# Attention interleaved with the SGU half of the input projection in an 8-core encoder layer

## The chip, the cores and the metric

One Trainium2 chip, all 8 cores. Each core runs the same program on its own tokens and nothing is exchanged between them. The metric is the device time in microseconds of the slowest core for one launch.

## What is computed

One layer of an encoder with two parallel halves, on 12 sequences of 2048 tokens, width 2048. Cut to what matters here (per sequence):

```python
h = x @ w_in                       # 2048 x 3584: q (8 heads) | k (2) | v (2) | u (1024) | gv (1024)
attn = window_attention(q, k, v)   # keys within 128 tokens, ALiBi penalty, a sink term per head
z = gelu(h[..., o2:]); u, gv = z[..., :1024], z[..., 1024:]
gv = layer_norm(gv)                # over its 1024 columns
sgu = u * (W_s @ gv + b_s)         # per chunk of 128 tokens, 8 groups of 128 columns
x = layer_norm(ALPHA * x + concat(attn, sgu) @ w_o)
x = layer_norm(ALPHA * x + (silu(x @ w_gate) * (x @ w_up)) @ w_down)   # inner width 5632
```

## The kernel before

**Tiles.** A core owns 3072 tokens, six tiles (t = 0 to 5) of 512 tokens, four blocks of 128 each. A halo block on either side gives the keys and values of the neighbours. Every tile goes through the same phases, in this order on TensorE:

- A: q (8 pieces of weights, L501), k (2 pieces, L516 and L518), v (2 pieces, L538), u (8 pieces, L553, Gelu at L558 into the upper half of `QU`), gv (8 pieces, L570). A gv piece holds two k-chunks times all 1024 columns, and its matmuls fill all eight banks of PSUM at once. Then two groups of two blocks go through Gelu (L581), `ln_group` (statistics L479 to L483, square root on ScalarE L488, reciprocal L490) and the normalization L590 to L595 into `gv`.
- C (`phase_C`): for each of the 4 blocks and 2 key heads (8 steps), and for each of 3 key blocks j: a score matmul (L610), VectorE adds the ALiBi penalty into `ein` (L618, four instructions of 128 columns), ScalarE takes the exp into `pT` (L635, L636 with a bias at the edges), and TensorE multiplies with V (L642) and with ones (L643, the denominator). After the third j VectorE adds the sink (L651), takes the reciprocal (L656) and writes the normalized product into the lower half of `xTm` (L659).
- D: the spatial gating matmuls (L670), on VectorE plus the bias (L680, which reads two banks as one operand `mx`) and times u (L682) into the upper half of `xTm`.
- E: w_o in two halves of 1024 columns (L716, all eight banks), the residual sum (L726), LayerNorm, transposes (L739) into `QU`, which then holds the normalized x1.
- F: the FFN in 11 groups: gate (L760) and up (L763), Silu (L769), product (L773, into `h1T`), down (L789), sum (L802). Between them the next tile's input is transposed (L448), from the staging buffer `xs`.

**Weights.** At the start the Pool queue converts all weights from f32 to bf16 in DRAM, 176 pieces of 512 KB (L372), in batches of eight that signal together. Each tile reads all 176 again, through a ring of ten slots, on the SP queue (L385). `done(i)` marks a piece as used and lets the piece ten further on be loaded; SP works in order. The residual input and the LayerNorm parameters of phase E (L697, L704) go over the same queue, at the point where phase E begins in the program.

**Order.** Each engine executes its own instructions in program order. `P.op` registers each operation with what it reads and writes, and a tracker derives the semaphore waits. It works with byte intervals, and keeps one record for each distinct interval (a set of ranges) of a tensor. A write looks at all records that overlap, takes their last writer and readers as dependencies, and then makes itself the last writer of each of these records. PSUM intervals are rounded to whole banks, and a read of PSUM is registered as a write. Records are never dropped:

```python
for r in list(recs.values()):
    if r is mine or _overlap(r, ivs, lo, hi):
        r.rs = []
        r.w = o
```

Of the kernel before, what the change touches and what calls it, by code (L numbers as in the profile page):

```python
# [6 lines left out]
F32 = mybir.dt.float32  # L7
# [224 lines left out]
def build(ntiles=NTILE, stop_after="F", dbg=None):  # L232
# [30 lines left out]
    with es:  # L263
        def sb(name, shape, dt):
# [12 lines left out]
        pT = sb("pT", [128, 3, 512], BF16)  # L277
# [20 lines left out]
              "nload": 0, "cid": 0, "done": -1, "lnr": 0}  # L298
# [195 lines left out]
        def phase_A(t, base):  # L494
# [52 lines left out]
            for m in range(8):  # L547
                pc = piece_ap(base + 12 + m)
                b = bank()

                def f(e, pc=pc, b=b):
                    for k in range(KC):
# [4 lines left out]
                done(base + 12 + m)  # L557
# [4 lines left out]
            for j in range(8):  # L562
                pc = piece_ap(base + 20 + j).rearrange("p (a b) -> p a b", b=1024)

                def f(e, pc=pc, j=j):
                    for kk in range(2):
                        k = 2 * j + kk
                        for b in range(NBLK):
                            for n in range(2):
                                ins = e.matmul(ps[:, b * 2 + n, :], lhsT=xTm[:, k, b * 128:(b + 1) * 128],  # L570
                                               rhs=pc[:, kk, n * 512:(n + 1) * 512],
                                               start=(k == 0), stop=(k == KC - 1))
                    return ins
                P.op("pe", f, reads=[pc, xTm[:]], writes=[ps[:, i, :] for i in range(8)])
                done(base + 20 + j)
            for b0 in range(0, NBLK, 2):
                zs = []
                for b in (b0, b0 + 1):
                    s = rot("tmp4", 2)
                    for n in range(2):  # L580
                        P.op("act", lambda e, s=s, b=b, n=n: e.activation(out=tmp4[:, s, n * 512:(n + 1) * 512],  # L581
                                                                         in_=ps[:, b * 2 + n, :],
                                                                         func=AF.Gelu_apprx_tanh),
                             reads=[ps[:, b * 2 + n, :]], writes=[tmp4[:, s, n * 512:(n + 1) * 512]])
                    zs.append(tmp4[:, s, :])
                mr = ln_group(zs, 1024)
                for i, b in enumerate((b0, b0 + 1)):
                    z = zs[i]
                    mean, rstd = mr[i]
                    P.op("dve", lambda e, z=z, mean=mean, rstd=rstd: e.tensor_scalar(  # L590
                        out=z, in0=z, scalar1=mean, scalar2=rstd, op0=ALU.subtract, op1=ALU.mult),
                        reads=[z, mean, rstd], writes=[z])
                    P.op("dve", lambda e, z=z: e.tensor_tensor(out=z, in0=z, in1=lnsg[:], op=ALU.mult),
                         reads=[z, lnsg[:]], writes=[z])
                    P.op("dve", lambda e, z=z, b=b: e.tensor_tensor(out=gv[:, b, :], in0=z, in1=lnsb[:], op=ALU.add),  # L595
                         reads=[z, lnsb[:]], writes=[gv[:, b, :]])
# [373 lines left out]
```

How the kernel before makes its waits and increments, by code:

```python
        def run(eng_name, e):  # L203
            seen = {}
            for o in streams[eng_name]:
                waits = {}
                for d in o.deps:
                    if d.dma_key is not None:
                        key, val = ("dma", d.dma_key), d.dma_val
                    else:
                        key, val = ("eng", d.eng), d.semval
                    if waits.get(key, 0) < val:
                        waits[key] = val
                for key, val in waits.items():
                    if seen.get(key, 0) < val:
                        e.wait_ge(sems[key], val)
                        seen[key] = val
                ins = o.fn(e)
                if o.dma_key is not None:
                    ins.then_inc(sems[("dma", o.dma_key)], 16)
                elif o.signal:
                    ins.then_inc(sems[("eng", eng_name)], 1)
            if eng_name == "sp":
                for key in self.final_keys:
                    e.wait_ge(sems[("dma", key)], self.final_dma[key])
```

## Time and profile before

| | us |
|---|---|
| median of 2 runs (lowest, highest) | 5885.69 (5881.29, 5890.09) |
| the profiled execution's own time | 5879.72 |
| its span, slowest core (core 2) | 5878.2 |
| spans of the 8 cores | 5844.5 to 5878.2 |
| TensorE busy | 4203.6 (72%) |
| VectorE busy | 1971.2 (34%) |
| ScalarE busy | 564.7 (10%) |

All cores have nearly the same span and a mean granted clock of 0.838 to 0.844 of full speed, so one core stands for all. The clock of TensorE has two levels here, 1.2 GHz (0.50) and 2.4 GHz (1.00); a mean between them tells how the time was divided. In a timeline row the bracket gives the idle time of the engine before it and what ended it. Rows of several instructions are merged ones.

### The profile page before, as it was taken

The page shows a single profiled execution, that of the slowest core. Times are in us where ns is not written, and L with a number is a line of the kernel's source. Part 1 is how long each engine was busy: PE and PEld are TensorE (multiplying, and loading weights), DVE is VectorE, ACT ScalarE, POOL GpSimd, SP SyncE. Part 2 cuts the span into 40 slices and gives each one's busy share as a digit, 9 for nine tenths or more (in the row PEclk, how much of TensorE's full clock was granted, in tenths as well). Part 3 has the DMA queues.
Part 4 walks back from the last instruction along what each step waited for, and adds up shares of the span by engine and source line. Part 5 has one row for each costly group of instructions (what it writes and reads, how often), then busy time and mean ns, then how long its engine had stood idle before and what let it go on. Part 6 is the DMA issues. An engine that isn't in the chain of part 4 may idle for free.

```text
span 5878.2 us, 50964 instructions; the slowest of 8 cores (5844.5 to 5878.2 us)
## 1 busy us (share of the span) xinstructions
PE 4203.6 (72%) x18691; PEld 1922.4 (33%) x19056; DVE 1971.2 (34%) x2954; ACT 564.7 (10%) x926; POOL 178.7 (3%) x204
## 2 busy tenths in 40 slices
PE   3527864558269998358998458998556998647996
PEld 2203422224034444124444123444223443313442
DVE  0053221113542323442234343334333235243335
ACT  1110000001100001101001101001101000101000
POOL 1111101100000000000000000000000000000000
PEclk7757987779579999579999678999768999868998
DMA  9999999994114444113444213444312444302443
GB/s 154 158 143 148 186 163 154 147 171 154 46 63 151 151 179 144 72 58 131 157 157 167 91 57 108 151 164 173 107 47 89 162 158 167 138 29 86 155 146 122
DMA packets 403139, 764.91 MB, mean 130 GB/s; under 512 B 239632, under 2 KB 241936, under 8 KB 392976
## 3 DMA queue, kind: packets, MB, share of 16 engines
q1 hardware_dynamic: 170640, 644.18, 31.9%
q0 software_dynamic: 232256, 117.45, 18.0%
q8 instruction: 157, 2.57, 0.2%
q14 instruction: 86, 0.70, 0.0%
HBM read 828.65 MB, written 117.44 MB: 161 GB/s over the span
## 4 chain that ended last, share of the span: by engine, by line
PE 57%; issue 21%; DVE 13%; ACT 3%; POOL 3%; DMA 1%; DVEq 0%; another core or an unknown queue 0%; ACTq 0%; SPq 0%; POOLq 0%
PE ps L760 13%; PE ps L789 13%; PE ps L763 13%; PE ps L716 5%; POOL wsc L372 3%; PE ps L553 3%; PE ps L570 2%; PE ps L501 2%; DVE sb_rden L656 2%; DVE sb_stat L479 2%; DVE sb_ein L618 2%; PE ps L642 1%; ACT sb_pT L635 1%; DVE sb_x L690 1%; DVE sb_x L692 1%
## 5 line engine op out<-in xcount | busy, mean ns | idle before, releaser
L760 PE MATMUL ps<-sb_QU,sb_ring 128*128 128x512 bf16 x4101 | 975.6, 390 | 214.1 <-DMA sb_ring<-wsc 200.8
L789 PE MATMUL ps<-sb_ring,sb_h1T 128*128 128x512 bf16 x4153 | 925.4, 380 | 57.3 <-DMA sb_ring<-wsc 52.9
L763 PE MATMUL ps<-sb_QU,sb_ring 128*128 128x512 bf16 x4155 | 950.8, 379 | 3.6
L773 DVE TENSOR_TENSOR sb_h1T<-sb_sg,ps 128x512 bf16<-128x512 f32 x264 | 181.6, 688 | 1904.0 <-ACT sb_sg L769 1904.0
L802 DVE TENSOR_TENSOR sb_x<-sb_x,ps 128x512 f32<-128x512 f32 x960 | 660.1, 688 | 410.4 <-PE ps L789 333.4
L760 PEld LDWEIGHTS ps<-sb_QU,sb_ring 128*128 128x128 bf16 x4224 | 421.5, 100 | 733.9 <-issue 261.1
L789 PEld LDWEIGHTS ps<-sb_ring,sb_h1T 128*128 128x128 bf16 x4224 | 400.7, 98 | 565.0 <-issue 111.3
L763 PEld LDWEIGHTS ps<-sb_QU,sb_ring 128*128 128x128 bf16 x4224 | 413.1, 98 | 498.6
L642 PE MATMUL ps<-sb_pT,sb_vv 128*128 128x512 bf16 x144 | 84.3, 585 | 593.3 <-ACT sb_pT L635 362.8
L769 ACT ACTIVATE sb_sg<-ps 128x512 f32<-128x512 f32 x264 | 157.8, 598 | 2657.0 <-PE ps L763 2656.9
L716 PE MATMUL ps<-sb_ring,sb_xTm 128*128 128x512 bf16 x1500 | 352.7, 397 | 82.9 <-DVE sb_xTm L682 45.4
L479 DVE BATCH_NORM_STATS2 sb_stat<-sb_tmp 128x6 f32<-128x512 f32 x48 | 30.8, 685 | 715.0 <-ACT sb_tmp L581 715.0
L618 DVE SCALAR_TENSOR_TENSOR sb_ein<-sb_distm,sb_nslope,ps 128x128 f32<-128x128 f32 x576 | 161.5, 344 | 261.3 <-PE ps L610 261.2
L642 PEld LDWEIGHTS ps<-sb_pT,sb_vv 128*128 128x128 bf16 x144 | 14.9, 104 | 710.1 <-issue 710.1
L716 PEld LDWEIGHTS ps<-sb_ring,sb_xTm 128*128 128x128 bf16 x1536 | 154.8, 101 | 279.5 <-issue 114.6
L739 PE MATMUL ps<-sb_ident,sb_x 128*128 128x128 f32 x384 | 98.7, 426 | 202.9 <-DVE sb_x L692 162.4
L501 PE MATMUL ps<-sb_xTm,sb_ring 128*128 128x512 bf16 x750 | 183.3, 403 | 75.1 <-ACT sb_QU L506 72.8
L448 PE MATMUL ps<-sb_ident,sb_xs 128*128 128x128 f32 x576 | 100.7, 310 | 166.7 <-DMA sb_xs<-xin 113.8
L553 PE MATMUL ps<-sb_xTm,sb_ring 128*128 128x512 bf16 x750 | 179.2, 397 | 51.8 <-DMA sb_ring<-wsc 27.6
L570 PE MATMUL ps<-sb_ring,sb_xTm 128*128 128x512 bf16 x750 | 169.3, 383 | 25.2 <-DMA sb_ring<-wsc 19.1
L726 DVE SCALAR_TENSOR_TENSOR sb_x<-sb_x,ps 128x512 f32<-128x512 f32 x96 | 62.8, 685 | 365.1 <-PE ps L716 360.0
L656 DVE RECIPROCAL sb_rden<-sb_rden 128x512 f32<-128x512 f32 x48 | 160.9, 3353 | 4.9
(65 smaller groups left out, 2286.4 us busy)
## 6 DMA issues: line engine op xcount, KB each, us to landing
sb_ring<-wsc SPq DMA_DIRECT2D x1056, 512.0 KB, 4.2
sb_xs<-xin SPq DMA_DIRECT2D x72, 512.0 KB, 4.7
sb_lnp<-ln SPq DMA_DIRECT2D x24, 1024.0 KB, 10.1
sb_x<-xin SPq DMA_DIRECT2D x24, 1024.0 KB, 15.2
yc<-sb_x POOLq DMA_DIRECT2D x24, 1024.0 KB, 7.0
wsc<-w_gate POOLq DMA_DIRECT2D x44, 512.0 KB, 57.4
wsc<-w_up POOLq DMA_DIRECT2D x44, 512.0 KB, 45.2
wsc<-w_down POOLq DMA_DIRECT2D x44, 512.0 KB, 34.7
```

Of the source, the lines that this page charges most:

```text
L372: P.op("pool", lambda e, dst=dst, src=src: e.dma_start(out=dst, in_=src), reads=[src], writes=[dst], dma_key=("conv", i0 // CONV_BATCH))
L501: ins = e.matmul(ps[:, b, :], lhsT=pc[:, k * 128:(k + 1) * 128], rhs=xTm[:, k, :], start=(k == 0), stop=(k == KC - 1))
L553: ins = e.matmul(ps[:, b, :], lhsT=pc[:, k * 128:(k + 1) * 128], rhs=xTm[:, k, :], start=(k == 0), stop=(k == KC - 1))
L570: ins = e.matmul(ps[:, b * 2 + n, :], lhsT=xTm[:, k, b * 128:(b + 1) * 128], rhs=pc[:, kk, n * 512:(n + 1) * 512], start=(k == 0), stop=(k ...
L618: ins = e.scalar_tensor_tensor(out=ein[:, es_, hh * 128:(hh + 1) * 128], in0=distm[:, j, :], scalar=nslope[:, h:h + 1], in1=ps[:, sbk, hh ...
L656: P.op("dve", lambda e, rs_=rs_: e.reciprocal(out=rden[:, rs_, :], in_=rden[:, rs_, :]), reads=[rden[:, rs_, :]], writes=[rden[:, rs_, :]])
L716: ins = e.matmul(ps[:, b * 2 + n, :], lhsT=xTm[:, k, b * 128:(b + 1) * 128], rhs=pc[:, kk, n * 512:(n + 1) * 512], start=(k == 0), stop=(k ...
L760: e.matmul(ps[:, bg, :], lhsT=pg[:, k * 128:(k + 1) * 128], rhs=QU[:, k, :], start=(k == 0), stop=(k == KC - 1))
L763: ins = e.matmul(ps[:, bu, :], lhsT=pu[:, k * 128:(k + 1) * 128], rhs=QU[:, k, :], start=(k == 0), stop=(k == KC - 1))
L773: P.op("dve", lambda e, s=s, bu=bu, dst=dst: e.tensor_tensor(out=dst, in0=sg[:, s, :], in1=ps[:, bu, :], op=ALU.mult), reads=[sg[:, s, :], ...
L789: ins = e.matmul(ps[:, b0 + n, :], lhsT=h1T[:, g % 2, kk, b * 128:(b + 1) * 128], rhs=pcs[kk][:, n * 512:(n + 1) * 512], start=(kk == 0), ...
L802: P.op("dve", lambda e, sl=sl, b0=b0, n=n: e.tensor_tensor(out=sl, in0=sl, in1=ps[:, b0 + n, :], op=ALU.add), reads=[sl, ps[:, b0 + n, :]] ...
```

## The change

Phases C and D and the u and gv parts of phase A become one phase, `phase_BCD`. Its 16 weight pieces are put between the steps of attention:

- The weight order changes: the 8 gv pieces come first and are cut otherwise (four k-chunks times 512 columns: n = 0, 1 outside, kq = 0 to 3 inside), the 8 u pieces behind them.
- The banks are divided: 0 to 3 for weight pieces (a gv piece writes all four, one for each block; u piece m writes bank m % 4), 4 and 5 in turn for scores, 6 and 7 for the product with V and the denominator.
- Step i (block i // 2, key head i % 2) issues two scores with their ein and exp, piece 2i, the third score, piece 2i + 1, and then, one step late, the V and ones matmuls and the normalization of step i - 1 (`attn_pv`). `pT` has six slots for that, and all three V matmuls come ahead of the three ones matmuls.
- The LayerNorm of gv is one group of four blocks, registered with piece 7. Its f32 buffers are `tmp4` for blocks 0 and 1 and the idle `h1T` for blocks 2 and 3.
- The attention result goes to `mixA`, which is the memory of `xs`, since `xTm` is still being read; w_o reads it from there (`mixT_kb`).
- Phase D follows at the end, with banks in pairs as before.

The diff, cut:

```diff
-        pT = sb("pT", [128, 3, 512], BF16)
+        pT = sb("pT", [128, 6, 512], BF16)
...
+        for n in range(2):
+            for kq in range(4):
+                pieces.append((win_r[:, 4 * kq:4 * kq + 4, 2560 + n * 512:2560 + (n + 1) * 512], 4, 512))
         for m in range(8):
             colpiece(win_r, 1536 + m * 128)
-        for j in range(8):
-            pieces.append((win_r[:, 2 * j:2 * j + 2, 2560:3584], 2, 1024))
...
+        def zg(b):
+            return tmp4[:, b, :] if b < 2 else zg_alias[:, b - 2, :]
+
+        mixA = xs[:].rearrange("p a b -> p (a b)").bitcast(BF16).rearrange("p (a b) -> p a b", b=512)
+
+        def mixT_kb(k, b):
+            if k < 8:
+                return mixA[:, k, b * 128:(b + 1) * 128]
+            return xTm[:, k, b * 128:(b + 1) * 128]
+
+        def inproj_piece(t, base, idx):
+            if idx < 8:
+                n, kq = idx // 4, idx % 4
+                pc = piece_ap(base + 12 + idx).rearrange("p (a b) -> p a b", b=512)
+
+                def f(e, pc=pc, kq=kq):
+                    for kk in range(4):
+                        k = 4 * kq + kk
+                        for b in range(NBLK):
+                            ins = e.matmul(ps[:, b, :], lhsT=xTm[:, k, b * 128:(b + 1) * 128], rhs=pc[:, kk, :],
+                                           start=(k == 0), stop=(k == KC - 1))
+                    return ins
+                P.op("pe", f, reads=[pc, xTm[:, 4 * kq:4 * kq + 4, :]], writes=[ps[:, i, :] for i in range(4)])
+                done(base + 12 + idx)
+                if kq == 3:
+                    for b in range(NBLK):
+                        P.op("act", lambda e, b=b, n=n: e.activation(out=zg(b)[:, n * 512:(n + 1) * 512],
+                                                                    in_=ps[:, b, :], func=AF.Gelu_apprx_tanh),
+                             reads=[ps[:, b, :]], writes=[zg(b)[:, n * 512:(n + 1) * 512]])
+                    if n == 1:
+                        zs = [zg(b) for b in range(NBLK)]
+                        mr = ln_group(zs, 1024)
...
+            else:
+                m = idx - 8
+                pc = piece_ap(base + 12 + idx)
+                b = m % 4
...
+        def attn_scores(t, i, j):
+            b, hk = i // 2, i % 2
+            kb = b + j
+            sbk = 4 + rot("sbank", 2)
+            qsl = QU[:, hk * 4:(hk + 1) * 4, b * 128:(b + 1) * 128]
+            ksl = kT[:, hk, kb * 128:(kb + 1) * 128]
+            so = ps[:, sbk, :].rearrange("p (a b) -> p a b", b=128)
+            P.op("pe", lambda e: e.matmul(so, lhsT=ksl, rhs=qsl, start=True, stop=True),
+                 reads=[ksl, qsl], writes=[ps[:, sbk, :]])
+            es_ = rot("ein", 3)
...
+            pslot = (i % 2) * 3 + j
...
+        def attn_pv(t, i):
+            b, hk = i // 2, i % 2
+            ob, db = 6, 7
+
+            def f(e):
+                for j in range(3):
+                    pslot = (i % 2) * 3 + j
+                    e.matmul(ps[:, ob, :], lhsT=vv[:, b + j, hk * 128:(hk + 1) * 128], rhs=pT[:, pslot, :],
+                             start=(j == 0), stop=(j == 2))
+                for j in range(3):
+                    pslot = (i % 2) * 3 + j
+                    ins = e.matmul(ps[:, db, :], lhsT=ones[:], rhs=pT[:, pslot, :], start=(j == 0), stop=(j == 2))
+                return ins
+            psl = pT[:, (i % 2) * 3:(i % 2) * 3 + 3, :]
+            P.op("pe", f, reads=[vv[:, b:b + 3, hk * 128:(hk + 1) * 128], psl, ones[:]],
+                 writes=[ps[:, ob, :], ps[:, db, :]])
...
+            dst = mixA[:, hk * 4:(hk + 1) * 4, b * 128:(b + 1) * 128]
...
+        def phase_BCD(t, base):
+            for i in range(8):
+                attn_scores(t, i, 0)
+                attn_scores(t, i, 1)
+                inproj_piece(t, base, 2 * i)
+                attn_scores(t, i, 2)
+                inproj_piece(t, base, 2 * i + 1)
+                if i >= 1:
+                    attn_pv(t, i - 1)
+            attn_pv(t, 7)
...
-                                    ins = e.matmul(ps[:, b * 2 + n, :], lhsT=xTm[:, k, b * 128:(b + 1) * 128],
+                                    ins = e.matmul(ps[:, b * 2 + n, :], lhsT=mixT_kb(k, b),
...
-            phase_C(t)
-            phase_D(t)
+            phase_BCD(t, base)
```

## Rows read from the trace of the kernel before

**Rows 1.** The page: span, Pool's DMA queue (packets, MB, share), an issue line.
```profile
span 5878.2 us, 50964 instructions; the slowest of 8 cores (5844.5 to 5878.2 us)
...
q0 software_dynamic: 232256, 117.45, 18.0%
...
sb_x<-xin SPq DMA_DIRECT2D x24, 1024.0 KB, 15.2
```

**Rows 2.** Windows: length, busy time (instructions) per engine, clock, DMA share, GB/s.
```profile
3216.60:3446.70 230.10, 95.75 (x354) 35.09 (x361) 97.00 (x182) 33.85 (x53) 0.00 (x0) 0.64 0.19 66
4121.10:4351.00 229.90, 95.68 (x353) 35.15 (x360) 96.91 (x182) 33.85 (x53) 0.00 (x0) 0.64 0.19 66
...
3604.60:4062.00 457.40, 441.48 (x2042) 202.57 (x2082) 154.28 (x229) 35.96 (x62) 0.00 (x0) 1.00 0.44 160
```

**Rows 3.** Groups by line, tile 3's stage: busy, mean ns | idle before, releasers.
```profile
L642 PE MATMUL ps<-sb_pT,sb_vv 128*128 128x512 bf16 x24 | 14.1, 586 | 96.5 <-ACT sb_pT L635 58.1 <-ACT sb_pT L636 38.4
```

**Rows 4.** Waits in tile 0's FFN, 559 to 1337 us: total, times, longest.
```profile
PE ps L760 <- DMA sb_ring<-wsc: 200.8, 7, 53.9
```

**Rows 5.** Timeline of TensorE, tile 0: start, us, instruction, [idle before].
```profile
1275.49 5.87 PE L760 MATMUL ps<-sb_QU,sb_ring 128*128 128x512 bf16 x15 [53.88 <-DMA sb_ring<-wsc]
```

**Rows 6.** Timeline, start of the u pieces of tile 3, ScalarE and TensorE.
```profile
3216.61 2.36 ACT L544 ACTIVATE sb_vv<-ps 128x256 bf16<-128x256 f32 x6 [9.41 <-PE ps L538]
3220.05 1.28 ACT L558 ACT_TABLE_LOAD   x1 [1.08 <-PE ps L553]
3221.35 0.60 ACT L558 ACTIVATE sb_QU<-ps 128x512 bf16<-128x512 f32 x1
...
3222.09 8.75 PE L553 MATMUL ps<-sb_xTm,sb_ring 128*128 128x512 bf16 x32 [2.12 <-ACT sb_QU L558]
```

**Rows 7.** Timeline, end of a step of attention in tile 3.
```profile
3317.09 0.63 PE L643 MATMUL ps<-sb_pT,sb_ones 128*128 128x512 bf16 x1
...
3317.83 1.12 DVE L651 TENSOR_SCALAR sb_rden<-ps,sb_esk 128x128 f32<-128x128 f32 x4 [2.27 <-PE ps L643]
...
3322.52 0.69 DVE L659 TENSOR_TENSOR sb_xTm<-ps,sb_rden 128x512 bf16<-128x512 f32 x1
3323.13 1.11 DVE L618 SCALAR_TENSOR_TENSOR sb_ein<-sb_distm,sb_nslope,ps 128x128 f32<-128x128 f32 x4
```

**Rows 8.** Timeline of TensorE, one piece of 16 matmuls in the FFN.
```profile
3571.57 3.62 PE L760 MATMUL ps<-sb_QU,sb_ring 128*128 128x512 bf16 x16
```

**Rows 9.** Timeline of TensorE, second half of w_o in tile 3.
```profile
3482.28 8.01 PE L716 MATMUL ps<-sb_ring,sb_xTm 128*128 128x512 bf16 x29 [5.92 <-DVE sb_x L726]
```

**Rows 10.** Windows (columns as in rows 2) that begin where TensorE restarts.
```profile
3165.60:3171.10 5.50, 5.46 (x13) 1.90 (x14) 5.16 (x3) 0.00 (x0) 0.00 (x0) 0.50 0.01 3
...
3482.30:3485.10 2.80, 2.80 (x7) 0.97 (x8) 0.00 (x0) 0.00 (x0) 0.00 (x0) 0.50 0.00 0
...
3599.70:3604.60 4.90, 4.06 (x14) 2.26 (x15) 0.00 (x0) 1.19 (x2) 0.00 (x0) 0.50 0.17 57
3222.30:3225.70 3.40, 3.40 (x9) 1.21 (x8) 0.00 (x0) 0.00 (x0) 0.00 (x0) 0.50 0.16 66
```

**Rows 11.** Timeline of VectorE, LayerNorm of gv, blocks 2 and 3 of tile 3.
```profile
3293.61 1.28 DVE L479 BATCH_NORM_STATS2 sb_stat<-sb_tmp 128x6 f32<-128x512 f32 x2
...
3295.41 1.29 DVE L479 BATCH_NORM_STATS2 sb_stat<-sb_tmp 128x6 f32<-128x512 f32 x2
...
3299.23 0.81 DVE L590 TENSOR_SCALAR sb_tmp<-sb_tmp,sb_stat,sb_lnr 128x1024 f32<-128x1024 f32 x1
...
3302.61 0.81 DVE L590 TENSOR_SCALAR sb_tmp<-sb_tmp,sb_stat,sb_lnr 128x1024 f32<-128x1024 f32 x1
```

**Rows 12.** Timeline, phase D of tile 3 and the first w_o matmul.
```profile
3436.19 1.22 DVE L680 TENSOR_TENSOR sb_tmp<-ps,sb_bsb 128x1024 f32<-128x1024 f32 x1
...
3444.91 1.23 DVE L682 TENSOR_TENSOR sb_xTm<-sb_tmp,sb_QU 128x1024 bf16<-128x1024 f32 x1
...
3446.66 3.62 PE L716 MATMUL ps<-sb_ring,sb_xTm 128*128 128x512 bf16 x8 [7.51 <-DVE sb_xTm L682]
```

More of the change, by code:

```diff
@@ L546, in phase_A @@
                      reads=[ps[:, vb[blk], 0:256]], writes=[vv[:, blk, :]])
-            for m in range(8):
-                pc = piece_ap(base + 12 + m)
-                b = bank()
+        zg_alias = h1T[:].rearrange("p a b c -> p (a b c)").bitcast(F32).rearrange("p (a b) -> p a b", b=1024)
+        def zg(b):
[5 more added lines that the diff above has]
+            return xTm[:, k, b * 128:(b + 1) * 128]
@@ new lines, in inproj_piece @@
+        def inproj_piece(t, base, idx):
[19 more added lines that the diff above has]
+                        mr = ln_group(zs, 1024)
+                        for b in range(NBLK):
+                            z = zs[b]
+                            mean, rstd = mr[b]
+                            P.op("dve", lambda e, z=z, mean=mean, rstd=rstd: e.tensor_scalar(
+                                out=z, in0=z, scalar1=mean, scalar2=rstd, op0=ALU.subtract, op1=ALU.mult),
+                                reads=[z, mean, rstd], writes=[z])
+                            P.op("dve", lambda e, z=z: e.tensor_tensor(out=z, in0=z, in1=lnsg[:], op=ALU.mult),
+                                 reads=[z, lnsg[:]], writes=[z])
+                            P.op("dve", lambda e, z=z, b=b: e.tensor_tensor(out=gv[:, b, :], in0=z, in1=lnsb[:],
+                                                                           op=ALU.add),
+                                 reads=[z, lnsb[:]], writes=[gv[:, b, :]])
+            else:
+                m = idx - 8
+                pc = piece_ap(base + 12 + idx)
+                b = m % 4
@@ L576, in phase_A @@
[L576 to L596, printed above, removed]
@@ L664, in phase_D, with f @@
-        def phase_D(t):
+        def attn_scores(t, i, j):
[9 more added lines that the diff above has]
+            def f(e):
+                for hh in range(4):
+                    h = hk * 4 + hh
+                    ins = e.scalar_tensor_tensor(out=ein[:, es_, hh * 128:(hh + 1) * 128],
+                                                 in0=distm[:, j, :], scalar=nslope[:, h:h + 1],
+                                                 in1=ps[:, sbk, hh * 128:(hh + 1) * 128],
+                                                 op0=ALU.mult, op1=ALU.add)
+                return ins
+            P.op("dve", f, reads=[distm[:], nslope[:], ps[:, sbk, :]], writes=[ein[:, es_, :]])
+            pslot = (i % 2) * 3 + j
+            if kb == 0:
+                bias = hb[:, 2 * t:2 * t + 1]
+            elif kb == 5:
+                bias = hb[:, 2 * t + 1:2 * t + 2]
+            else:
+                bias = None
+            def f(e):
+                if bias is None:
+                    return e.activation(out=pT[:, pslot, :], in_=ein[:, es_, :], func=AF.Exp)
+                return e.activation(out=pT[:, pslot, :], in_=ein[:, es_, :], func=AF.Exp, bias=bias)
+            P.op("act", f, reads=[ein[:, es_, :]] + ([bias] if bias is not None else []),
+                 writes=[pT[:, pslot, :]])
@@ L678, in phase_D @@
                 usl = QU[:, 8:16, b * 128:(b + 1) * 128]
[L680 to L684 removed]
+                z = zg(b)
+                P.op("dve", lambda e, z=z, mx=mx: e.tensor_tensor(out=z, in0=mx, in1=bsb[:], op=ALU.add),
+                     reads=[mx, bsb[:]], writes=[z])
+                P.op("dve", lambda e, z=z, dst=dst, usl=usl: e.tensor_tensor(
+                    out=dst, in0=z.rearrange("p (a b) -> p a b", b=128), in1=usl, op=ALU.mult),
+                    reads=[z, usl], writes=[dst])
         def ln_apply(buf, mean, rstd):
@@ L719, in f @@
                         return ins
-                    P.op("pe", f, reads=[pc, xTm[:, 2 * kp:2 * kp + 2, :]], writes=[ps[:, i, :] for i in range(8)])
+                    msrc = mixA[:, 2 * kp:2 * kp + 2, :] if kp < 4 else xTm[:, 2 * kp:2 * kp + 2, :]
+                    P.op("pe", f, reads=[pc, msrc], writes=[ps[:, i, :] for i in range(8)])
                     done(base + nh * 8 + kp)
```

104 lines of the change are left out of this document (22 added, 82 removed).

## The prediction

> **What bounds the kernel now.** I read the page first: the execution spans 5878.2 us [rows 1]. Then the stage table: the stretch between the end of the V projection and the first w_o matmul takes 230.1 us in tile 3 and 229.9 us in tile 4, with TensorE busy for 95.7 us and VectorE for 97.0 us of it, at a mean granted clock of 0.64; the FFN of the same tile is 457.4 us of TensorE at clock 1.00 with 441.5 us busy [rows 2]. The reader should see that this stretch is bound by neither engine: they take turns. The groups by line say where: the probability-times-V matmul of L642 is preceded by 96.5 us of idle TensorE, all of it waiting for the exp of L635/L636 [rows 3]. Tile 0 is another kernel: its FFN waits 200.8 us at L760 for weight pieces [rows 4], the last time for 53.88 us, up to 1275.49 us [rows 5]. That is the end of the conversion of weights to bf16, which the Pool queue issues without asking any compute engine.
>
> **What the merge can't touch.** In tile 0 the stage may shrink by any amount and the FFN still waits for the last converted batch. So tile 0 gives 0. The reordered pieces move the same bytes, 8 of them in 4096 packets instead of 2048. The queue's 18.0% of 16 engines' 5878.2 us over 232256 packets is 73 ns each [rows 1], so the price lies between 0 and 2048 x 73 ns / 16 = 9 us; the packets are half as long, and I take 0.
>
> **A dependency that the diff doesn't show.** The tracker keeps one record per distinct interval and, on a write, sets `r.w = o` in every record that overlaps. Two old records get in the way from tile 1 on. (1) Phase D reads two banks as one interval (`mx`), which leaves a record for each of the pairs 0-1, 2-3, 4-5, 6-7; a read of PSUM counts as a write. After it a writer of one bank waits for the last reader of its partner. The trace shows it: the second u piece goes to another bank than the first, yet starts at 3222.09 after 2.12 us idle, just behind the first one's Gelu, which ran 3221.35 to 3221.95 [rows 6]. (2) The FFN reads all of `QU`, so after a Gelu into `QU[:, 8+m]` each reader of `QU[:, 0:8]` waits for that Gelu. In the new loop (1) makes each score matmul wait for VectorE's ein of the one before (banks 4 and 5 are a pair, so there is no double buffer), and (2) makes the score matmul behind a u piece wait for the Gelu of that piece.
>
> **One loop with gv pieces (i = 2, 3).** Start the clock at the end of pv(i-2) on TensorE. VectorE does rden, reciprocal, product and then the first ein of the next block: from the end of the ones matmul (3317.09 + 0.63 = 3317.72) to the end of that ein (3323.13 + 1.11 = 3324.24), 6.52 us [rows 7]. Only then may the second score matmul go (+0.15; in [rows 6] TensorE restarts 0.14 us behind the Gelu), and behind it stand, in TensorE's order, a piece, the third score, a piece and pv of six matmuls. A piece of 16 matmuls takes 3.62 us with its drain of 0.17, so 3.45 us [rows 8]; a matmul is 0.216. Sum: 6.52 + 0.15 + 0.22 + 3.45 + 0.22 + 3.45 + 1.30 + 0.17 = 15.5 us at clock 1.00. TensorE idles for about 6.3 us of it in one piece. A wait of 5.92 us at L716 [rows 9] ends in a clock of 0.50 for 2.8 us after the restart; two others show 4.9 and 5.5 us [rows 10]. Mean 4.4 us at half speed loses 2.2 us. One loop: 17.7 us, two: 35.4. (For the half and for the full clock, the same sum with other matmul times stands under the rivals.)
>
> **One loop with u pieces (i = 4 to 7).** The third score now waits for exp-to-Gelu table load and Gelu: piece ended 3220.0, load 1.28 us from 3220.05, Gelu to 3221.95, restart 3222.09, thus 2.1 us [rows 6], plus 0.17 of drain. This 2.12 us wait also cost a spell of 3.4 us at 0.50 [rows 10], so 1.7 us; the wait comes just after the clock has risen, and I charge two thirds, 1.1. Loop: 15.5 + 2.3 + 2.2 + 1.1 = 21.1 us, four: 84.4. ScalarE has three exps and two Gelus in it (0.60 each, if an exp of 512 columns is as long as the Gelu) and four loads (1.28), 8.1 us, which stays hidden apart from that wait. The Trainium skill, page "ScalarE: Activation LUTs", section "What ACT_TABLE_LOAD costs", puts a switch at about 2.66 us with its drain, and under "Rules for kernel authors" it says to finish one set before switching: against this change. The load in the row is 1.28 us and the Gelu begins 0.02 us behind it, so the trace shows no such drain there; by the page's figure each loop would be an estimated 1.4 us longer, 28 us in all.
>
> **The start (i = 0, 1).** gv pieces use banks 0 to 3, so the first waits for six V copies, 2.36 us [rows 6] + 0.15. Then four pieces, 13.8; two free scores and a third, 0.66; s(1,1) waits for ein(1,0), 0.38 + 0.11 + 1.12 + 0.15 = 1.8; pv(0) 1.5. Sum 20.3, and 1.0 for a slow spell after the early gaps: 21.3.
>
> **The LayerNorm of gv.** It comes behind piece 7 in VectorE's order and pv(2)'s normalization comes behind it. From the end of piece 7: table load and Gelu 2.0; statistics of four blocks at 1.80 each (3293.61 to 3295.41), 7.2; square root 3.82 - 1.80 = 2.0; four applies at 3.38 (3299.23 to 3302.61), 13.5 [rows 11]. That is 24.7; then 6.4 until the next ein ends, 31.1 in all. Less pv (1.5) and the 6.5 already in the loop, the LN adds 23.1. TensorE stands idle meanwhile; before, the same work stood ahead of attention.
>
> **The tail.** From the end of pv(6): normalization 5.4, then pv(7), whose banks 6-7 it holds, 2.8 at half clock; its normalization 5.4; then phase D's four pairs, 3436.19 to 3446.14 = 9.95, of which w_o need not await the last product (1.23), + 0.15 [rows 12]: 22.5.
>
> **Sum.** 21.3 + 35.4 + 23.1 + 84.4 + 22.5 = 186.7 us against 230.1 [rows 2], 43.4 us per tile, 217 us for five. Hidden at no cost: residual loads, now issued behind the last piece; x1 is needed some 52 us later (22 of tail, then w_o from 3446.66 [rows 12] to 3482.28 - 5.92 [rows 9], 30) and takes 15.2 us to land [rows 1]. If it came later than that, w_o's first sums would wait. Against the profiled execution's own 5879.7 us: 5663; the median of the two runs is 6 us higher, 5669, say 5665.
>
> **Rivals.** (a) *Half clock to the end.* If the gaps keep the clock at 0.50 (1.2 GHz) through the stage, 512 columns take 0.427 us (13 matmuls in 5.46 us of [rows 10]), a piece 6.83 and pv 2.76. Loops: 23.9 and 26.3; start 36.1, two loops 47.8, LN 21.8, four loops 105.2, tail 22.5: 233.4, i.e. 3.3 us per tile slower, 5902. This is the rival on the other side; it decides at a mean clock of about 0.5 in the stage. For it: two gaps per loop. Against: TensorE has 5 to 9 us of dense work after each, and every restart in the rows got its clock back within 5.5 us. The Trainium skill, "TensorE: Matmul & The Clock Gate", section "A second HAM failure mode: psum-queue depth-cycling", describes such loops swinging between both levels rather than staying low, which would lie between this and my forecast; the rows so far show the swing. (b) *Clock full throughout*, couplings in force: 20.3 + 31.0 + 23.1 + 71.2 + 22.3 = 167.9, 62.2 per tile, 5575. Against: the 5.92 us row. (c) *No coupling, the overlap works as drawn.* The loop is then 6.6 + 0.22 + 3.45 + 1.47 = 11.7 us, the stage about 143 with slow spells, 87 per tile: 5450. Against: [rows 6]. (d) *Unforeseen order costs* that eat the gain: around 5850.
>
> **Chances.** Forecast 0.52 (own range 5600 to 5760), (a) or most of it 0.18, (b) 0.12, (c) 0.10, (d) 0.08. A range of 5560 to 5800 leaves out (c), and (a) and (d) mostly. A change under 2% (118 us) is about what a measurement here can't tell from none: faster by more 0.76, within 0.20, slower 0.04.
>
> **What would show it.** Right: tiles 1 to 5 shorter by 43 us each with the stage near 187; tile 0's last wait for a piece still ending near 1275 us; score matmuls waiting for VectorE's ein, and from i = 4 for the Gelu; a TensorE gap of some 30 us per tile at the LN; mean clock in the stage about 0.7. Wrong: a loop near 11.7 us (no coupling), clock near 0.5 (rival a), tile 0 shorter, or w_o's sums waiting for x1.

## The result

Against the kernel before the changed one takes 0.9647 of the time (95% interval 0.959 to 0.9703); a second series gave 0.9597 (0.9552 to 0.9642). On the 5885.69 us of the table above that is 5678 and 5648 us, where 5665 was forecast. In 6 of the 10 executions before and 4 of the 11 of the changed kernel the cores of one die or of both run at a lower mean clock (in the profiled one of the changed kernel cores 2 and 3, with a stretch at 0.81); the ratios leave such executions out, and the rows and ranges over cores below such cores, but the plain medians, 5709.54 us (11 executions, 5652.08 to 6258.31) against 6194.19 us (10), hold them, and so their ratio is 0.922. The rows below are of core 7 (span 5673.6 us, mean clock 0.868).

Windows of the changed kernel, tile 3, columns as in rows 2: first the whole stretch from the last V matmul to the first w_o matmul, then its five parts: steps 0 and 1, steps 2 and 3, LayerNorm and step 4, steps 5 to 7, tail.

```profile
3147.70:3331.80 184.10, 93.31 (x364) 38.97 (x362) 95.33 (x181) 53.93 (x68) 0.00 (x0) 0.77 0.25 83
...
3147.70:3168.20 20.50, 17.11 (x80) 7.44 (x77) 6.73 (x24) 8.40 (x14) 0.00 (x0) 1.00 0.34 105
3168.20:3204.40 36.20, 23.17 (x84) 9.23 (x82) 16.89 (x36) 8.67 (x13) 0.00 (x0) 0.76 0.18 59
3204.40:3247.80 43.40, 11.27 (x41) 4.39 (x40) 27.77 (x47) 11.35 (x15) 0.00 (x0) 0.65 0.08 25
3247.80:3309.20 61.40, 35.85 (x124) 14.01 (x123) 25.34 (x54) 24.82 (x28) 0.00 (x0) 0.81 0.15 50
3309.20:3331.80 22.60, 5.91 (x40) 3.90 (x40) 18.60 (x20) 0.68 (x2) 0.00 (x0) 0.68 0.87 303
```

The stretch fell from 230.1 us [rows 2] to 184.1; 186.7 was forecast. TensorE and VectorE do the same work as before (93.3 and 95.3 us against 95.7 and 97.0): what went is idle time of both. The clock rose from 0.64 to 0.77. The parts show where it is still lost: in the third, 43.4 us long, TensorE works 11.3.

The timeline of TensorE shows the steps themselves: step 2 (pieces of gv), the LayerNorm, and step 4 with the start of step 5 (pieces of u). L617 is a score, L570 a gv piece, L601 a u piece, L652 and L656 are V and ones. The last row is the window of the first 2.6 us of the slow piece.

```profile
3168.07 0.38 PE L617 MATMUL ps<-sb_QU,sb_kT 128*128 128x512 bf16 x1
3174.96 0.59 PE L617 MATMUL ps<-sb_QU,sb_kT 128*128 128x512 bf16 x1 [6.51 <-DVE sb_ein L624]
3175.34 6.33 PE L570 MATMUL ps<-sb_ring,sb_xTm 128*128 128x512 bf16 x16
3181.51 0.38 PE L617 MATMUL ps<-sb_QU,sb_kT 128*128 128x512 bf16 x1
3181.72 3.62 PE L570 MATMUL ps<-sb_ring,sb_xTm 128*128 128x512 bf16 x16
3185.18 0.81 PE L652 MATMUL ps<-sb_pT,sb_vv 128*128 128x512 bf16 x3
3185.83 0.81 PE L656 MATMUL ps<-sb_pT,sb_ones 128*128 128x512 bf16 x3
...
3234.50 0.58 PE L617 MATMUL ps<-sb_QU,sb_kT 128*128 128x512 bf16 x1 [29.90 <-DVE sb_ein L624]
3234.88 5.58 PE L601 MATMUL ps<-sb_xTm,sb_ring 128*128 128x512 bf16 x16
3242.69 0.38 PE L617 MATMUL ps<-sb_QU,sb_kT 128*128 128x512 bf16 x1 [2.23 <-ACT sb_QU L606]
...
3248.78 0.38 PE L617 MATMUL ps<-sb_QU,sb_kT 128*128 128x512 bf16 x1 [0.96 <-ACT sb_QU L606]
3254.48 0.59 PE L617 MATMUL ps<-sb_QU,sb_kT 128*128 128x512 bf16 x1 [5.32 <-DVE sb_ein L624]
...
3174.90:3177.50 2.60, 2.54 (x7) 0.97 (x8) 1.12 (x4) 2.54 (x3) 0.00 (x0) 0.50 0.02 6
```

Every wait that the prediction named is there: the second score behind the first one's ein (6.51 us), the score behind a u piece for its Gelu (2.23), the 29.9 us of the LayerNorm. One wait it did not name: the first score of step 5 waits 0.96 us for the Gelu of the second u piece. It costs little, because VectorE needs the time anyway: the wait for the ein behind it is 5.32 us, where it is 6.51 in step 2. The first piece after the long wait takes 6.33 us and begins at clock 0.50; the second, in the same step, takes 3.62, the time of a piece at clock 1.00 [rows 8].

Tile 0 gains nothing in the end. Its stage, 270 to 275 us before, takes 156 to 157 us now, but its FFN then waits longer for converted weights: the second row, from 549 to 1359 us, has 290.4 us in all, where [rows 4] has 200.8. The last of these waits is 61.18 us long, 53.88 in [rows 5].

```profile
1297.57 6.53 PE L785 MATMUL ps<-sb_QU,sb_ring 128*128 128x512 bf16 x16 [61.18 <-DMA sb_ring<-wsc]
...
PE ps L785 <- DMA sb_ring<-wsc: 290.4, 9, 61.2
```

**A measure for the rest.** Tile 0 ends some 20 us earlier or later from core to core. From the first q matmul of tile 1 to the last instruction, however, the cores of one execution agree to ten microseconds or better. This time, "tiles 1 to 5", is read from the timelines and used below beside the total; differences are between the means over the cores. The stage (from the last V matmul to the first w_o matmul) is that of one core in tile 3; over tiles 1 to 5 of all cores its mean is 228.8 us before and 183.3 in the changed kernel.

| kernel | tiles 1 to 5, us | stage of tile 3, us |
|---|---|---|
| before | 4535 to 4541 | 230.1 |
| changed | 4312 to 4316 | 184.1 |
| bank pairs uncoupled (e1) | 4095 to 4099 | 164.7 |
| QU uncoupled (e2) | 4303 to 4308 | 182.7 |
| both uncoupled (e3) | 3993 to 3996 | 143.1 |
| before, bank pairs uncoupled (e4) | 4371 to 4372 | 219.3 |
| changed, idle matmuls in the waits (e5) | 4265 to 4275 | 176.6 |
| both, V ahead, Gelus together (e6) | 3859 to 3864 | 116.8 |
| as e6, LayerNorm cut up (e7) | 3816 to 3820 | 108.3 |
| changed, old cut of gv pieces (e8) | 4314 to 4315 (two cores) | |
| changed, most of the LayerNorm left out (e9) | 4224 to 4234 | 168.4 |
| changed, once more (e10) | 4312 to 4319 | |
| as e6, Gelus behind their own piece (e11) | 3887 to 3891 | 121.8 |

### The profile page after: what moved, and what is told of

Its sections match the earlier page's. It is cut to its first block, busy times and chain, and to the rows that moved or that the text cites. A ratio compares the mean times of both kernels' runs of the same rounds, so it can differ in the third digit from the quotient of the medians.

```text
span 5767.9 us, 50901 instructions; the slowest of 8 cores (5647.8 to 5767.9 us)
## 1 busy us (share of the span) xinstructions
PE 4249.5 (74%) x18691; PEld 1962.5 (34%) x19056; DVE 1968.7 (34%) x2948; ACT 683.6 (12%) x1015; POOL 178.9 (3%) x204
## 4 chain that ended last, share of the span: by engine, by line
PE 59%; issue 22%; DVE 12%; POOL 3%; ACT 3%; DMA 1%; DVEq 0%; SPq 0%; ACTq 0%; POOLq 0%
PE ps L785 14%; PE ps L814 14%; PE ps L788 14%; PE ps L740 5%; PE ps L601 3%; PE ps L570 3%; POOL wsc L373 3%; DVE sb_rden L671 2%; PE ps L502 2%; DVE sb_stat L480 2%; DVE sb_x L714 1%; DVE sb_x L716 1%; PE ps L539 1%; DVE sb_rden L666 1%; DVE sb_x L751 1%
## 5 line engine op out<-in xcount | busy, mean ns | idle before, releaser
L785 PE MATMUL ps<-sb_QU,sb_ring 128*128 128x512 bf16 x4101 | 998.4, 396 | 312.9 <-DMA sb_ring<-wsc 299.3
L814 PE MATMUL ps<-sb_ring,sb_h1T 128*128 128x512 bf16 x4153 | 955.4, 389 | 87.6 <-DMA sb_ring<-wsc 81.8
L788 PE MATMUL ps<-sb_QU,sb_ring 128*128 128x512 bf16 x4155 | 972.3, 385 | 3.9
L617 PE MATMUL ps<-sb_QU,sb_kT 128*128 128x512 bf16 x144 | 60.6, 430 | 406.1 <-DVE sb_ein L624 346.2
L740 PE MATMUL ps<-sb_ring,sb_xs 128*128 128x512 bf16 x750 | 191.3, 420 | 94.6 <-DVE sb_h1T L704 50.2
L502 PE MATMUL ps<-sb_xTm,sb_ring 128*128 128x512 bf16 x750 | 180.4, 398 | 76.7 <-ACT sb_QU L507 72.9
L601 PE MATMUL ps<-sb_xTm,sb_ring 128*128 128x512 bf16 x750 | 224.5, 461 | 2.7 <-issue 1.9
L570 PE MATMUL ps<-sb_ring,sb_xTm 128*128 128x512 bf16 x750 | 196.7, 420 | 19.1 <-DMA sb_ring<-wsc 13.6
L740 PE MATMUL ps<-sb_ring,sb_xTm 128*128 128x512 bf16 x750 | 168.1, 381 | 4.2 <-DMA sb_ring<-wsc 3.2
L617 PEld LDWEIGHTS ps<-sb_QU,sb_kT 128*128 128x128 bf16 x144 | 14.2, 98 | 446.9 <-issue 440.1
L841 POOL DMA_DIRECT2D yc<-sb_x x24 | 17.9, 746 | 4470.3 <-DVE sb_x L716 4470.3
```

The source lines that it names most:

```text
L502: ins = e.matmul(ps[:, b, :], lhsT=pc[:, k * 128:(k + 1) * 128], rhs=xTm[:, k, :], start=(k == 0), stop=(k == KC - 1))
L570: ins = e.matmul(ps[:, b, :], lhsT=xTm[:, k, b * 128:(b + 1) * 128], rhs=pc[:, kk, :], start=(k == 0), stop=(k == KC - 1))
L601: ins = e.matmul(ps[:, b, :], lhsT=pc[:, k * 128:(k + 1) * 128], rhs=xTm[:, k, :], start=(k == 0), stop=(k == KC - 1))
L740: ins = e.matmul(ps[:, b * 2 + n, :], lhsT=mixT_kb(k, b), rhs=pc[:, kk, n * 512:(n + 1) * 512], start=(k == 0), stop=(k == KC - 1))
L785: e.matmul(ps[:, bg, :], lhsT=pg[:, k * 128:(k + 1) * 128], rhs=QU[:, k, :], start=(k == 0), stop=(k == KC - 1))
L788: ins = e.matmul(ps[:, bu, :], lhsT=pu[:, k * 128:(k + 1) * 128], rhs=QU[:, k, :], start=(k == 0), stop=(k == KC - 1))
```

## Experiments

The theory: two records of the tracker set the steps' length, a slow clock after each wait adds 2 to 3 us, and the LayerNorm stands in line. The rivals: the waits belong to the banks, not to the records; the long pieces are no matter of the clock; the LayerNorm is hidden.

### The coupled bank pairs (e1, e4)

```diff
-                     reads=[mx, bsb[:]], writes=[z])
+                     reads=[ps[:, p0, :], ps[:, p0 + 1, :], bsb[:]], writes=[z])
```

The same edit, at the same place, was made in the changed kernel (e1) and in the kernel before (e4). No instruction changes, only what is registered.

> The changed kernel, but phase D registers its read of two PSUM banks as two reads, so no record joins a pair of banks; the QU record stays. Theory (both couplings are real): in tiles 1 to 5 the second score matmul of a step no longer waits for the first one's ein, the steps with gv pieces (now 18.4 and 17.7 us) fall to 12 to 13 us; the steps with u pieces still wait for the Gelu behind the exps, 16.4 us plus a slow spell of 2.2, so 18 to 19 us (now 19.6 to 21.8). Outside the stage the q pieces stop waiting for every other copy (45 to about 29 us) and the transposes lose their 0.89 us waits. Some 20 us in the stage and 30 us outside, per tile: 250 us less than the changed kernel, about 5420. Rival (the waits are no matter of the records, but of the banks themselves): the 1.4 and 6.5 us waits for the ein stay and the time is that of the changed kernel, 5650 to 5700.

> The kernel before, with phase D's read of two banks registered as two reads. Theory: the same coupling costs it in phase A and the transposes: q pieces 45 to about 28 us, u pieces 34.5 to 28, the transposes 10 us in the FFN, together some 30 to 35 us per tile, so 5885 - 165 = about 5720. Rival (coupling harmless before, hidden behind other waits): within 1% of the kernel before.

In e1 tiles 1 to 5 took 217 us less than in the changed kernel, where 250 were expected; its fastest execution took 5440.9 us. TensorE's timeline of e1: the q pieces of tile 3, then the third score of step 3, then that of step 5.

```profile
2974.34 27.57 PE L502 MATMUL ps<-sb_xTm,sb_ring 128*128 128x512 bf16 x125
...
3059.60 0.58 PE L617 MATMUL ps<-sb_QU,sb_kT 128*128 128x512 bf16 x1 [2.85 <-DVE sb_ein L624]
...
3120.79 0.59 PE L617 MATMUL ps<-sb_QU,sb_kT 128*128 128x512 bf16 x1 [6.27 <-ACT sb_QU L606]
```

The wait for the ein is 2.85 us and stands at the third score, as it should with two free score banks; from step 4 on the wait has moved to the Gelu (6.27 us), which in ScalarE's order comes behind both exps. The rival is out: no bank was changed, only what is registered. The stage lost 19.4 us, as expected, the rest of a tile 24 instead of 30: the q pieces run through in 27.6 us, 45.5 in the changed kernel.

In e4 the kernel before gained 166 us in tiles 1 to 5 (fastest execution 5711.1 us). TensorE's timeline of e4 with its q pieces:

```profile
3080.39 27.79 PE L501 MATMUL ps<-sb_xTm,sb_ring 128*128 128x512 bf16 x128
```

The window of its stage, columns as above:

```profile
3129.10:3348.40 219.30, 93.42 (x361) 35.09 (x360) 96.72 (x182) 33.07 (x53) 0.00 (x0) 0.64 0.20 70
```

So the coupling is real, and it is older than the change: one registered operand cost the kernel before 33 us per tile, about 10 of them in the stage (219.3 us for 230.1 in tile 3) and 23 outside, 18 of these in the q pieces (27.8 us for 45.5). The rival for e4 (under 1%) is out: 166 of some 5870 us is 2.8%. Set against that base, interleaving is worth more than it seemed: with the bank pairs uncoupled in both kernels (e4 to e1) tiles 1 to 5 lose 274 us, from the kernel before to the changed one 222.

### The QU record alone, and both (e2, e3)

```diff
-                        P.op("pe", f, reads=[pg, pu, QU[:]], writes=[ps[:, bg, :], ps[:, bu, :]])
+                        P.op("pe", f, reads=[pg, pu, QU[:, 0:8, :], QU[:, 8:16, :]],
+                             writes=[ps[:, bg, :], ps[:, bu, :]])
```

e3 has this edit and that of e1.

> The changed kernel, but the FFN registers its read of QU as two halves; the bank pairs stay coupled. Theory: the 2.23 us wait of the third score for the Gelu and the wait of 0.93 us after pv go away, the steps with u pieces fall from 19.6-21.8 to about 17.7 us, as those with gv pieces; 11 us per tile, 55 us in all, about 5610. The waits for the ein stay. Rival: the Gelu wait is a true one (table load and bank), nothing moves.

> Both. Theory: all steps at 12 to 13 us, since exp and Gelu with four table loads (8.1 us) fit in; stage about 184 - 45 = 140 us, 30 us outside: 75 per tile, about 5290. Rival (ScalarE's table loads become the bound once the coupling is gone): the steps with u pieces stay over 15 us and the total over 5350.

e2 missed its expectation: 9 us in tiles 1 to 5, not 55. TensorE's timeline of e2, the second piece of step 4 and the second score of step 5, tells why:

```profile
3204.11 3.61 PE L601 MATMUL ps<-sb_xTm,sb_ring 128*128 128x512 bf16 x16 [1.90 <-ACT sb_QU L606]
...
3215.68 0.59 PE L617 MATMUL ps<-sb_QU,sb_kT 128*128 128x512 bf16 x1 [6.45 <-DVE sb_ein L624]
```

The score no longer waits, but the piece behind it waits for the same Gelu (1.90 us), because its bank is the partner of the bank that the Gelu reads. The wait had two causes, either of which was enough, and taking one away shows nearly nothing. The 0.93 us that the first score used to wait are gone too, but the wait for the ein grows by as much (6.45 us for 5.36). With both couplings gone (e3) the stage is 143.1 us, 41 less than in the changed kernel, and the fastest execution took 5347.1 us. The rows are the window of e3's stage and, from its timeline, a third score of a step with u pieces with the piece behind it and the ones matmuls of this step and the next:

```profile
2990.70:3133.80 143.10, 83.95 (x356) 36.64 (x362) 94.48 (x181) 52.53 (x68) 0.00 (x0) 0.82 0.30 107
...
3077.00 0.38 PE L617 MATMUL ps<-sb_QU,sb_kT 128*128 128x512 bf16 x1 [2.78 <-DVE sb_ein L624]
3077.24 5.30 PE L601 MATMUL ps<-sb_xTm,sb_ring 128*128 128x512 bf16 x16
...
3083.02 0.81 PE L656 MATMUL ps<-sb_pT,sb_ones 128*128 128x512 bf16 x3
...
3096.52 0.81 PE L656 MATMUL ps<-sb_pT,sb_ones 128*128 128x512 bf16 x3
```

e1 is worth 217 us, e2 9, both 320: more than their sum, since e2's part shows only once the bank pairs are uncoupled. Of the 75 us per tile expected for e3, 64 came. The steps with u pieces take 13.5 us, not 12 to 13: a wait of 2.78 us for the ein is left, and the piece behind it takes 5.30 us instead of 3.62. The rival of e3, table loads as the bound with such steps over 15 us, is out, though the total is only just under its 5350 us.

### The clock behind a wait (e5)

```diff
+            if j == 0 and i >= 2 and i != 4:
+                ob_ = 9 - sbk
+                nfill = 22 if i < 4 else 18
+                qf = QU[:, 0, :]
+                def ff(e):
+                    for _ in range(nfill):
+                        ins = e.matmul(ps[:, ob_, :], lhsT=ksl, rhs=qf, start=True, stop=True)
+                    return ins
+                P.op("pe", ff, reads=[ksl, qf], writes=[ps[:, ob_, :]])
```

> The changed kernel with 22 (steps 2 and 3) or 18 (steps 5 to 7) idle matmuls of 512 columns behind the first score of a step, into the other score bank, so that TensorE works through most of its wait for the ein; their results are overwritten. The waits stay, only the clock can change. Theory (each such wait costs some 2 to 3 us of half clock afterwards): the first piece behind the wait takes 3.6 us instead of 5.0 to 6.3, steps 2 and 3 fall from 18.4 and 17.7 to about 15.6 us, steps 5 to 7 from 20.5 to about 18.5; 10 to 12 us per tile. Rival (the long first piece is no matter of the clock): nothing falls, and the steps get longer where the idle matmuls outlast the wait.

TensorE's timeline of e5, step 2, with the idle matmuls at L626:

```profile
3139.86 0.81 PE L666 MATMUL ps<-sb_pT,sb_ones 128*128 128x512 bf16 x3
...
3140.73 4.91 PE L626 MATMUL ps<-sb_QU,sb_kT 128*128 128x512 bf16 x22
3147.41 0.38 PE L617 MATMUL ps<-sb_QU,sb_kT 128*128 128x512 bf16 x1 [1.77 <-DVE sb_ein L634]
3147.64 3.61 PE L570 MATMUL ps<-sb_ring,sb_xTm 128*128 128x512 bf16 x16
...
3155.41 0.81 PE L666 MATMUL ps<-sb_pT,sb_ones 128*128 128x512 bf16 x3
...
3170.94 0.81 PE L666 MATMUL ps<-sb_pT,sb_ones 128*128 128x512 bf16 x3
```

The second score still goes at the same point behind the ein, but the piece after it takes 3.61 us, not 6.33, and steps 2 and 3 are 15.5 us long each (between the ones matmuls), exactly the sum that the prediction had for a full clock. They were 18.4 and 17.7: 2.9 and 2.2 us were the clock. Steps 5 to 7 fell only from 20.5 to 19.0 us on average, since the 2.23 us wait for the Gelu stays and is followed by slow pieces (5.3 us) in two of three. Adding work made tiles 1 to 5 45 us shorter, 9 per tile; 10 to 12 were expected. The rival is out. The Trainium skill, page "TensorE: Matmul & The Clock Gate", section "What's actually happening", says that the slow clock is the default and activity releases it; this run agrees, with useless activity.

### The LayerNorm in line (e9)

In this kernel the three passes of the gating LayerNorm are cut to the last (adding the bias), and statistics and square root are left out; the SGU half of the result is another.

```diff
-                        mr = ln_group(zs, 1024)
...
-                            P.op("dve", lambda e, z=z, mean=mean, rstd=rstd: e.tensor_scalar(
...
-                            P.op("dve", lambda e, z=z: e.tensor_tensor(out=z, in0=z, in1=lnsg[:], op=ALU.mult),
```

> The changed kernel without statistics, square root and normalization of the gating LayerNorm (only the last of three passes, plus the bias, is left, so the SGU half of the output is another): 4 x 1.23 us of VectorE remain of 24.7. Theory: the group of LN stands in line with attention, so the stage falls by its 18 to 20 us (184 to about 165) and the idle time of TensorE before step 4's second score from 29.9 to about 11 us. Rival (the LN is hidden beside TensorE's pieces): the stage falls by less than 8 us.

The window of e9's stage in tile 3 (one execution):

```profile
3108.80:3277.20 168.40, 95.97 (x361) 39.76 (x361) 80.57 (x156) 52.45 (x66) 0.00 (x0) 0.78 0.25 91
```

Its timeline of TensorE, the second score of step 4, which waited 29.90 us in the changed kernel:

```profile
3177.69 0.59 PE L609 MATMUL ps<-sb_QU,sb_kT 128*128 128x512 bf16 x1 [11.66 <-DVE sb_ein L616]
```

VectorE works 14.8 us less in the stage, this one wait is 18.2 us shorter (the square root and its round to ScalarE are gone too), and the stage is 15.7 us shorter, 16.3 on average over the tiles. So the LayerNorm lay in line with attention, and the rival (under 8 us) is out. The stage did not fall by the 18 to 20 us expected: in tile 3 about 2 us of the shorter wait went into slower pieces behind it, 6.00 and 5.12 us in step 4, where the changed kernel has 5.58 and 3.61.

### Tile 0 and the cut of the weights (e10, e8)

e10 is the changed kernel once more; e8 cuts the eight gv pieces as before. Its matmuls then multiply other weights, so the SGU half is another, while the work is the same.

```diff
-        for n in range(2):
-            for kq in range(4):
-                pieces.append((win_r[:, 4 * kq:4 * kq + 4, 2560 + n * 512:2560 + (n + 1) * 512], 4, 512))
+        for j in range(8):
+            pieces.append((win_r[:, 2 * j:2 * j + 2, 2560:3584], 2, 1024))
```

> The changed kernel itself, in the same series as the one with the old cut of the weights, so that tile 0 can be compared: tile 1 to the end 4312 to 4316 us on a core at full clock, as in its profile, and tile 1 starting near 1335 us.

> The changed kernel with the eight gv pieces cut as before (two chunks of k by 1024 columns, packets twice as long, 2048 fewer of them); the matmuls are unchanged and so multiply with wrongly ordered weights, the SGU half of the output is another. Theory (the new cut costs tile 0 between 0 and 9 us, taken as 0): last converted piece and start of tile 1 within 10 us of the changed kernel in the same series; tiles 1 to 5 the same within 5 us. Rival (the cut is why tile 1 started at 1335 to 1381 us in the profile, against 1308 to 1338 before): tile 1 starts some 20 us earlier.

Over all eight cores tile 1 started at 1317 to 1350 us in e10 (median 1333) and at 1321 to 1356 us in e8 (median 1343); in the profile of the kernel before it was 1308 to 1338, in that of the changed one 1335 to 1381. The old cut is not earlier, so the rival is out, and the totals agree too: 0.9597 of the kernel before for e10, 0.9606 (0.9535 to 0.9677) for e8. With 20 us between the cores of one execution and more between executions, a price of 0 to 9 us can't be told from nothing.

### A better order (e6, e11, e7)

Both couplings off, and in `phase_BCD`:

```diff
                 attn_scores(t, i, 1)
+                if i >= 1:
+                    attn_pv(t, i - 1)
                 inproj_piece(t, base, 2 * i)
                 attn_scores(t, i, 2)
                 inproj_piece(t, base, 2 * i + 1)
-                if i >= 1:
-                    attn_pv(t, i - 1)
```

That is e11. In e6 the two Gelus of a step also stand together behind its second piece; e7 is e6 with the LayerNorm cut up.

> Both couplings off, and the V and ones matmuls of the step before now stand ahead of the step's first piece, the two Gelus of a step behind its second piece (two table loads instead of four). VectorE's normalization then runs beside a piece: 6.5 us of VectorE and 5.3 us of TensorE no longer follow each other. Theory: a step takes 9 to 10.5 us (VectorE 8.7, TensorE 8.9), against 12.7 with both couplings off; stage 143 - 7 x 2.5 = about 125 us, 5347 - 90 = about 5260. Rival (the V matmuls now wait for the exp of the last score, which is only one piece old): steps stay at 12 us or more and the time over 5320.

> Both couplings off and the V matmuls ahead of the first piece, but the Gelus each behind their own piece, so that ScalarE still changes table four times per step from step 4 on. Theory (the new order of the V matmuls gives the gain, ScalarE's 8.1 us just fit): within 10 us of the order with two loads (tile 1 to the end 3862). Rival (the V matmuls wait for an exp that stands behind two table loads): steps 4 to 7 are 1.5 to 3 us longer each, 30 to 60 us in all, 3890 to 3920.

> As the one with the new order, and the LayerNorm of gv is cut up: statistics of two blocks behind steps 4 and 5 each, square root behind step 5, two applies behind steps 6 and 7 each. Theory: VectorE's work stays the same, but the idle 30 us of TensorE and the restart behind it go; the stage comes near VectorE's own 100 us: 110 to 118 us, another 10 to 15 per tile, about 5200. Rival (VectorE is the bound of the stage already): within 20 us of the one before.

The window of e6's stage in tile 3:

```profile
2938.10:3054.90 116.80, 77.14 (x360) 33.92 (x358) 94.11 (x181) 42.01 (x60) 0.00 (x0) 0.87 0.35 118
```

TensorE's timeline of e6, the second score of step 4 and the ones matmuls (L658) of two later steps:

```profile
3003.70 0.59 PE L619 MATMUL ps<-sb_QU,sb_kT 128*128 128x512 bf16 x1 [20.77 <-DVE sb_ein L626]
...
3012.43 0.81 PE L658 MATMUL ps<-sb_pT,sb_ones 128*128 128x512 bf16 x3
...
3021.27 0.81 PE L658 MATMUL ps<-sb_pT,sb_ones 128*128 128x512 bf16 x3
```

TensorE's timeline of e11 (core 2), the V matmuls behind two steps with u pieces:

```profile
3006.12 0.81 PE L652 MATMUL ps<-sb_pT,sb_vv 128*128 128x512 bf16 x2 [1.62 <-ACT sb_pT L640]
...
3036.87 0.81 PE L652 MATMUL ps<-sb_pT,sb_vv 128*128 128x512 bf16 x3 [1.84 <-ACT sb_pT L641]
```

The window of e7's stage:

```profile
2917.60:3025.90 108.30, 79.87 (x360) 34.79 (x358) 93.71 (x181) 42.01 (x60) 0.00 (x0) 0.89 0.41 141
```

In e6 the step shown takes 8.8 us (3012.43 to 3021.27), TensorE's own work without a wait; the next takes 9.5. The whole kernel takes 0.8901 (0.8833 to 0.8968) of the time before, fastest execution 5226.4 us. The Gelus behind their own piece (e11) cost 28 us in tiles 1 to 5, some 6 per tile. The theory (10 in all) missed and the rival (30 to 60) names the right wait: the V matmuls wait 1.1 to 1.8 us for an exp in steps 4 to 7, in e6 at most 0.56. On the total it can't be seen: 0.889 (0.8821 to 0.8959). Cutting up the LayerNorm (e7) takes another 45 us from tiles 1 to 5; the stage is then 108.3 us with 93.7 of VectorE. Its profiled execution shows no gain over e6 in the total (5246.4 us), because tile 1 started only at 1349 to 1424 us. The four others do: their cores, counted as above, took 5155 to 5227 us (median 5167), those of e6 5196 to 5268 (median 5214). So the late tile 0 belongs to that one execution; why it was late is open.

## Where the prediction was right and where it failed

The forecast was 5665 us, and the two ratios give 5678 and 5648. The bound, the sum of the stage and rival (a) came out as argued. The step that failed is the cause of the wait for the Gelu in the steps with u pieces. The prediction laid it on the QU record alone, as point (2) of its dependencies, and kept point (1), the bank pairs, for the waits for the ein. But the second u piece waits for the same Gelu through its bank pair: with the QU record gone (e2) tiles 1 to 5 gain 9 us, where 55 were expected, and the piece waits 1.90 us in place of the score's 2.23. Only without both records (e3) is the wait gone.

The terms, as forecast and as the windows of the changed kernel show them:

| term | forecast | measured |
|---|---|---|
| start, steps 0 and 1 | 21.3 | 20.5 |
| steps 2 and 3 | 35.4 | 36.2 |
| LayerNorm and step 4 | 23.1 + 21.1 = 44.2 | 43.4 |
| steps 5 to 7 | 63.3 | 61.4 |
| tail | 22.5 | 22.6 |
| stage | 186.7 | 184.1 |

- *What bounds it* (engines take turns): confirmed; the work of both engines stayed and the clock of the stage rose.
- *Tile 0 gives 0*: confirmed as a mechanism, since 116 us less in its stage brought tile 1 no earlier. The sign given for it, a last wait that still ends near 1275 us, did not hold in the profiled execution: it ended at 1274 to 1298 us, before at 1247 to 1276. In e10 it was 1255 to 1289, so the term is 0 give or take some 15 us, and why it moves between executions is open.
- *The coupled bank pairs*: confirmed by e1 and, in the kernel before, by e4. This step decided the size. Without it the forecast would have been rival (c), whose stage of 143 us is that of e3 (143.1), though with u steps of 13.5 us instead of its 11.7. Its total of 5450 was too high for e3 (5347.1): it counted the stage alone, while the same record also cost 23 to 24 us per tile outside it, most of it in the q pieces.
- *The QU record*: the failed step, as said above. The wait itself is there and has the forecast size (2.23 us for 2.3). The sum did not suffer, since a wait counts once however many causes it has; e2's expectation did.
- *The clock*: 2.2 us per long wait was forecast, 2.9 and 2.2 measured. The 1.1 us for the second wait of the steps with u pieces was a little high: those steps took 20.5 us on average for 21.1. The start needed no slow spell at all: the clock is 1.00 in the first part, and the 1.0 us charged there is about what it came in under (0.8).
- *The LayerNorm*: right in place and size (29.9 us of idle TensorE for "some 30"), and e9 shows it on the path.
- *Table loads*: hidden but for the wait, as forecast. The load takes 1.28 us before and after, and the wait of 2.23 us leaves no room for the 2.66 us of the Trainium skill, page "ScalarE: Activation LUTs", section "What ACT_TABLE_LOAD costs".
- *Residual loads*: hidden. In the window behind the first w_o matmul nothing waits for them.

Whole: 43.4 us per tile were forecast, 46.0 measured in the stage of tile 3 and 45.5 on average; the rest of a tile took about 1 us more, so that tiles 1 to 5 gained 222 us where 217 were forecast. The largest term that was off is the steps with u pieces, 21.1 us forecast for each and 20.5 measured. The total gained 208 us in one series (0.9647) and 237 us in the other (0.9597) on 5885.69. That both lie within 20 us of the forecast is in part luck, since tile 0 alone moves by as much.

Rival (a), half clock throughout, is out: 0.77 in the stage. Rival (b) is what e5 approaches: its steps 2 and 3 have (b)'s length. Rival (c) is out by e1 and e3, and (d), around 5850 us, by the total.

## What to carry to other kernels

Before counting on overlap from a new order, print or reason out which waits the dependency tracker will make; a single operand that spans two buffers can couple them for the rest of the program, and the trace of the old kernel already shows it as waits of the wrong partner. Look for every cause of a wait: two couplings can hide each other, and removing one then looks worthless. Where work moves into a stage bound by an alternation of two engines, put on the waiting engine what the other's result does not need, ahead of what it does (here V of the step before ahead of the first piece): that alone took 21 us more from the stage (143.1 in e3, 121.8 in e11). And a stretch that ends in a wait for something else gives nothing back: tile 0's stage lost 116 us here, and its end did not move.

## What the runs showed of the hardware

Idle matmuls made the kernel faster: 22 of them in a wait of 6.5 us cost nothing and brought the next piece of 16 matmuls from 6.33 to 3.61 us. A wait of 1.77 us left behind them did not lower the clock of that piece, while the 2.23 us wait for the Gelu was followed by a slow piece in some steps and not in others. The same holds for a 2.85 us wait for the ein in step 3: behind it a piece took 6.39 us in e1 and 3.62 us in e3, with the same work ahead of it. So behind a wait of 2 to 3 us the clock was low in some places and full in others.

A change of ScalarE's table costs its 1.28 us and no more in these traces: on core 7 of the changed kernel every load is followed by its ACTIVATE within 0.02 us, and 18 of them begin 0.02 us behind the ACTIVATE before.
